# Expert rows added into one row per token by the scatter, in a mixture-of-experts layer on one core

### Which function is being tuned?

```python
def _expert_ffn(t, idx, wts, w1, w3, w2):
    ...                                     # rows of t sorted by expert into blocks
    def expert_block(args):
        xb, e = args
        return (jax.nn.silu(xb @ w1[e]) * (xb @ w3[e])) @ w2[e]

    yb = lax.map(expert_block, (buf.reshape(n_blocks, EXPERT_BLOCK, d), block_expert))
    y_rows = yb.reshape(-1, d)[dest] * wts.reshape(-1)[order][:, None].astype(t.dtype)
    return jnp.zeros_like(t).at[tok].add(y_rows)

def _moe(t, w_router, router_bias, w1, w3, w2):
    idx, wts = _route(t, w_router, router_bias)   # two experts of one group, weights that sum to 1
    return _expert_ffn(t, idx, wts, w1, w3, w2)
...
# out = _rmsnorm(x + gate * _moe(...), final_norm_w)
```

### What does the change do?

The routing weights are brought into the order of the slots by a second one-hot product (`wonep`, `wtab`, `wcol`), and VectorE applies gate and weight in one instruction as a unit leaves PSUM. The buffer has one row per token and is filled with zeros during the projections; the scatter adds (`compute_op`) to it. The two scatters of a pair of side-by-side units wait for each other (`beside`), so that no two adding scatters are on the way at once there. One row per token is read back. At the end the residual's first half stays in PSUM, and VectorE adds the row read back to it; TensorE adds the second half with an identity. The scaling of the one-hot matrix moves from ScalarE into the VectorE instructions that make `onep`.

```diff
...
+            if x[0:2] == ("gate", MIX_ORDER[1]) and x[2] < NCH:
+                sp.wait_ge(const_in, 16)
+                rows_of = ybuf.rearrange("(r p) (q n) -> r p q n", p=P, n=2 * P)[x[2]]
+                sp.dma_start(rows_of, CT[:, C_MASK:C_MASK + 2 * P].unsqueeze(1).to_broadcast([P, 4, 2 * P])).then_inc(rows_zero, 16)
...
@@ -703,8 +709,7 @@
             sp.wait_ge(y_out[h], last * 16 + 16)
             sp.sem_inc(rows_home, 1)
         for c in range(NCH):
-            sp.dma_start(gat[:, :, c, :], ybuf.rearrange("(k c p) n -> p k c n", k=2, p=P)[:, :, c, :]
-                         ).then_inc(gat_in[c], 16)
+            sp.dma_start(gat[:, c, :], ybuf[c * P:c * P + P, :]).then_inc(gat_in[c], 16)
...
@@ -1188,8 +1193,8 @@
             elif k0 == "tab":
 
                 b = claim(pe, s)
+                pe.wait_ge(oneb_ready, 1)
                 for i in range(8):
-                    pe.wait_ge(tab_ready, i + 1)
                     ins = mm(bk(b)[:, 0:NTAB], onep[:, i, :], oneb[:, i, :], i == 0, i == 7)
                 ins.then_inc(full[b], 1)
...
         act_turn(0, 1)
+        b = claim(pe, ("wtab",))
+        pe.wait_ge(wonep_ready, 1)
+        for i in range(8):
+            ins = mm(bk(b)[:, 0:NTAB], wonep[:, i, :], oneb[:, i, :], i == 0, i == 7)
+        ins.then_inc(full[b], 1)
         down(0, 0, 1, 16)
         up_and_gate(0, 1, 2, 16, True)
         tokens_in(0, 1)
...
-        for c in range(NCH):
-            b = 4 + c % 2
-            if c >= 2:
-                pe.wait_ge(xrow_ready, c - 1)
-            for k in range(4):
-                ins = nc.tensor.transpose(bk(b)[:, k * P:k * P + P], H[:, k, c * P:c * P + P], ID)
-            ins.then_inc(xrow_full, 1)
-        mm(bk(NCH - 1), ID, CT[:, C_GE:C_GE + S], True, True)
-        pe.wait_ge(dgw_ready, 1)
+        pe.wait_ge(xs_ready[0], n + 1)
+        pe.wait_ge(xs_ready[1], nh + 1)
         for c in range(NCH):
             for k in range(4):
                 mm(bk(c)[:, k * P:k * P + P], H[:, 4 + k, c * P:c * P + P], ID, k == 0, False)
+        pe.wait_ge(y_read[0], n + 1)
+        pe.wait_ge(y_read[1], nh + 1)
+        for c in range(NCH):
+            for k in range(4):
+                ins = nc.tensor.transpose(bk(LOW[c])[:, k * P:k * P + P], H[:, k, c * P:c * P + P], ID)
+            ins.then_inc(xrow_full, 1)
         for c in range(NCH):
             pe.wait_ge(gat_in[c], 16)
-            for k in range(2):
-                ins = mm(bk(c), dgw[:, k, c, :], gat[:, k, c, S:D], False, k == 1)
-            ins.then_inc(fin2_ready, 1)
+            mm(bk(c), ID, gat[:, c, S:D], False, True).then_inc(fin2_ready, 1)
...
-            elif k0 == "tab":
-                act.wait_ge(oneb_ready, 1)
-                for i in range(8):
-                    A(oneb[:, i, :], oneb[:, i, :], ACT.Copy, scale=QC[:, Q_DST + i:Q_DST + i + 1]).then_inc(*t(tab_ready))
...
-        for c in range(NCH):
-            act.wait_ge(xrow_full, c + 1)
-            A(Xr[:, 0:4, c, :], bk(4 + c % 2).rearrange("p (k n) -> p k n", k=4), ACT.Copy).then_inc(xrow_ready, 1)
...
-        def rows_out(h, count, full_at):
+        def rows_out(h, count, full_at, col):
 
             v.wait_ge(y_full[h], full_at)
             v.wait_ge(y_out[h], 16 * count)
-            TT(ysb[h][:, :], YB[h], G2[:, :], ALU.mult).then_inc(y_read[h], 1)
+            V_.scalar_tensor_tensor(ysb[h][:, :], YB[h], wcol[:, col], G2[:, :], ALU.mult, ALU.mult).then_inc(y_read[h], 1)
...
-                link(TT(onep[:, :, :], RW[:, R_IH:R_IH + BLK].unsqueeze(1).to_broadcast([P, 8, BLK]), hb(bpf[:, 0], BLK),
-                        ALU.is_equal))
+                for i in range(8):
+                    V_.tensor_scalar(onep[:, i, :], RW[:, R_IH:R_IH + BLK], bpf[:, 0, i:i + 1], QC[:, Q_DST + i:Q_DST + i + 1],
+                                     ALU.is_equal, ALU.mult).then_inc(*t(dve_c))
...
                 link(V_.reciprocal(sml[:, 2], sml[:, 2]))
                 for k in range(2):
                     link(TT(wts[:, k, :], wts[:, k, :], sml[:, 2], ALU.mult))
+                for i in range(8):
+                    k, c = divmod(i, NCH)
+                    V_.tensor_scalar(wonep[:, i, :], RW[:, R_IH:R_IH + BLK], bpf[:, 0, i:i + 1], wts[:, k, c:c + 1],
+                                     ALU.is_equal, ALU.mult).then_inc(*t(wonep_ready if i == 7 else dve_c))
...
+            elif k0 == "wtab":
+                job_full(v, s)
+                V_.tensor_copy(wcol[:, :], bk(b)[:, 0:NTAB]).then_inc(*t(wcol_ready))
+                t.settle()
 
...
         def rows_sum(c):
 
             v.wait_ge(gat_in[c], 16)
-            v.wait_ge(xrow_ready, c + 1)
-            f = fin[:, c, 0:S].rearrange("p (k n) -> p k n", k=4)
-            link(V_.scalar_tensor_tensor(f, gat[:, 0, c, 0:S].rearrange("p (k n) -> p k n", k=4), wts[:, 0, c:c + 1],
-                                         Xr[:, 0:4, c, :], ALU.mult, ALU.add))
-            V_.scalar_tensor_tensor(fin[:, c, 0:S], gat[:, 1, c, 0:S], wts[:, 1, c:c + 1], fin[:, c, 0:S], ALU.mult,
-                                    ALU.add).then_inc(fin_ready, 1)
+            v.wait_ge(xrow_full, c + 1)
+            TT(fin[:, c, 0:S], gat[:, c, 0:S], bk(LOW[c]), ALU.add).then_inc(fin_ready, 1)
...
-        for k in range(2):
-            ins = TT(dgw[:, k, :, :], CT[:, C_ID:C_ID + P].unsqueeze(1).to_broadcast([P, NCH, P]), hb(wts[:, k, :], P), ALU.mult)
-            ins.then_inc(*t(dgw_ready if k else dve_c))
-        for c in range(NCH):
+        rows_sum(0)
+        rows_sum(1)
+        for c in range(2, NCH):
+            rows_norm(c - 2)
             rows_sum(c)
-            if c == 1:
-                rows_norm(0)
-        for c in range(1, NCH):
-            rows_norm(c)
+        rows_norm(NCH - 2)
+        rows_norm(NCH - 1)
...
             g_.sem_inc(idx_used, 1)
             G_.indirect_dma_start(out=row_half, in_=rows_[:, :], in_offset=None,
                                   out_offset=bass.IndirectOffsetOnAxis(ap=idx[:, 2 + h:3 + h], axis=0),
-                                  bounds_check=4 * S - 1, oob_is_err=False).then_inc(y_out[h], 16)
-
-        def rows_home_at(h, col, count):
+                                  bounds_check=2 * S - 1, oob_is_err=False, compute_op=ALU.add).then_inc(y_out[h], 16)
+
+        def rows_home_at(h, col, count, beside=None):
 
             g_.wait_ge(y_out[h], 16 * count - 16)
-            G_.tensor_copy(idx[:, 2 + h:3 + h], tabd[:, col]).then_inc(idx_ready[2 + h], 1)
+            G_.tensor_copy(idx[:, 2 + h:3 + h], tabt[:, col]).then_inc(idx_ready[2 + h], 1)
             g_.wait_ge(idx_ready[2 + h], count)
+            if beside is not None:
+                g_.wait_ge(y_out[1 - h], 16 * beside)
+                g_.sem_inc(idx_used, 1)
             g_.wait_ge(y_read[h], count)
             scatter(h, ysb[h])
...
+        g_.wait_ge(rows_zero, 16 * NCH)
...
                                 with g_.If(k < nh):
                                     if heavy:
-                                        rows_home_at(1, bass.ds(u * 2 + 1, 1), k + 2)
-                                    rows_home_at(0, bass.ds(u * 2, 1), u + 2)
+                                        rows_home_at(1, bass.ds(u * 2 + 1, 1), k + 2, u + 1)
+                                    rows_home_at(0, bass.ds(u * 2, 1), u + 2, k + 2 if heavy else None)
...
-    aps["ybuf"] = nc.dram_tensor("expert_rows", [2 * S, D], _mybir.dt.float32, kind="Internal").ap()
+    aps["ybuf"] = nc.dram_tensor("expert_rows", [S, D], _mybir.dt.float32, kind="Internal").ap()
...
```

More of the change, by code:

```diff
@@ L50 @@
 STRAIGHT = 4
+LOW = (4, 5, 6, 7)
 E0 = NE // 2
@@ L154, in timeline @@
     t += [("rtk", 6), ("ssq2",), ("rtk", 7), ("rt",)] + [("h2tr", c) for c in range(NCH)] + [("g2",), ("cnt",), ("pick", 0), ("bexp",), ("pick", 1),
-                                                                   ("up0",), ("tab",)]
+                                                                   ("up0",), ("tab",), ("wtab",)]
     return t
@@ L264, in bank_plan @@
             continue
+        elif k == "wtab":
+            b = 3
         else:
@@ L422, in build @@
     dg = [at("dg0", gf_at[0], [P, S]), at("dg1", gf_at[1], [P, S])]
-    Xr = at("Xr", 177344, [P, KD, NCH, P])
     G2 = at("G2", 193728 + C_MASK * 4, [P, S])
@@ L426, in build @@
     WR = at("WR", m0, [P, KD, NE]); m0 += 1024
-    um = at("um", m0, [P, UM_N]); m0 += up(UM_N * 4)
+    um = at("um", m0, [P, UM_N]); wcol = at("wcol", m0, [P, NTAB]); m0 += up(UM_N * 4)
     ru = at("ru", m0, [P, 2]); m0 += 32
     vrow = at("vrow", 193728 + (C_MASK + S) * 4, [P, 2, NTAB])
+    wonep = at("wonep", m0, [P, 8, BLK])
     swk = at("swk", m0, [P, KD, NE]); g16 = at("g16", m0, [P, 4, NCH, 16]); m0 += 1024
@@ L467, in build @@
     assert m0 <= 177344, m0
-    gat = at("gat", 0, [P, 2, NCH, D])
+    gat = at("gat", 0, [P, NCH, D])
     fin = at("fin", 32768, [P, NCH, D])
@@ L472, in build @@
     rs3 = at("rs3", 69632, [P, 5, NCH])
```

(23 more changed lines are left out.)

### What did one profiled run look like?

One profiled execution on the slowest core, in us unless ns is written; L12 is line 12 of the kernel. 1 busy time (PEld: TensorE's weight loads), 2 busy tenths in 40 slices (PEclk: granted clock), 3 DMA queues, 4 the chain that ended last, 5 costly groups with the idle time before them and its releaser, 6 DMA issues.

```text
span 1127.4 us, 16338 instructions
## 1 busy us (share of the span) xinstructions
PE 1073.5 (95%) x5795; PEld 685.6 (61%) x5795; DVE 561.6 (50%) x1007; ACT 321.2 (28%) x563; POOL 176.4 (16%) x255
## 2 busy tenths in 40 slices
PE   6999999999999999999999998999999999979985
PEld 4788888888777778777888875333333333323333
DVE  5777777666766778775644546121211121111214
ACT  4543222226444554433533342000000000000003
POOL 0000020001110324553000100222221121211220
PEclk9999999999999999999999999999999999999999
DMA  9522756550111222332322889999999999999975
GB/s 376 215 94 82 281 175 244 204 168 20 57 57 56 76 75 94 113 113 80 108 94 76 331 350 366 369 427 423 424 424 422 426 424 425 426 426 424 425 316 231
DMA packets 41996, 279.53 MB, mean 248 GB/s; under 512 B 7802, under 2 KB 8186, under 8 KB 30144
## 3 DMA queue, kind: packets, MB, share of 16 engines
q1 hardware_dynamic: 34496, 264.68, 58.5%
q0 software_dynamic: 7424, 13.80, 3.6%
HBM read 273.84 MB, written 13.40 MB: 255 GB/s over the span
## 4 chain that ended last, share of the span: by engine, by line
PE 75%; DMA 16%; DVE 5%; ACT 2%; issue 1%; SPq 0%; DVEq 0%; POOL 0%; POOLq 0%; ACTq 0%
PE psum L719 71%; DMA ering<-in_wb 6%; DMA ering<-in_wa 4%; DMA ada<-in_adaw 2%; PE psum L1069 2%; DMA xr<-token_rows,idx 2%; PE psum L735 1%; DMA gat<-expert_rows 1%; PE psum L759 1%; DMA WV<-in_wv 1%; DVE ring_lo L1597 0%; DVE amx L1884 0%; DVE sc L1873 0%; DVE orow L2198 0%; DMA expert_rows<-ysb,idx 0%
## 5 line engine op out<-in xcount | busy, mean ns | idle before, releaser
L719 PE MATMUL psum<-ering,xs 128*64 128x512 f32 x1056 | 238.6, 603 | 18.9 <-DMA ering<-in_wb 10.2
L719 PE MATMUL psum<-Hhi,ring_hi 128*128 128x512 f32 x472 | 188.1, 399 | 0.2
L719 PE MATMUL psum<-Hlo,ring_hi 128*128 128x512 f32 x472 | 185.4, 393 | 0.2 <-DVE Hlo L1597 0.2
L719 PE MATMUL psum<-Hhi,ring_lo 128*128 128x512 f32 x472 | 183.4, 391 | 0.0
L719 PEld LDWEIGHTS psum<-ering,xs 128*64 128x64 f32 x1056 | 75.5, 138 | 160.4 <-issue 141.3
L1597 DVE TENSOR_TENSOR ring_lo<-ring,ring_hi 128x1024 fp32r<-128x1024 f32 x87 | 106.9, 1229 | 98.2 <-ACT ring_hi L1283 96.8
L1597 DVE TENSOR_TENSOR sg<-sg,psum 128x256 f32<-128x256 f32 x66 | 27.8, 421 | 235.1 <-ACT sg L1283 234.0
L719 PE MATMUL psum<-ering,at 128*64 128x512 f32 x528 | 119.5, 598 | 2.2 <-ACT at L1283 2.0
L1283 ACT ACTIVATE ring_hi<-ring 128x1024 fp32r<-128x1024 f32 x87 | 92.2, 1060 | 67.6 <-DMA ring<-in_stream 46.2
L719 PEld LDWEIGHTS psum<-Hhi,ring_hi 128*128 128x128 f32 x472 | 88.9, 188 | 20.3 <-issue 1.0
L719 PEld LDWEIGHTS psum<-Hhi,ring_lo 128*128 128x128 f32 x472 | 88.5, 188 | 19.7
(11 more groups left out here) (358 smaller groups left out, 1416.9 us busy)
## 6 DMA issues: line engine op xcount, KB each, us to landing
ering<-in_w SPq DMA_DIRECT2D x28, 2048.0 KB, 21.7
ering<-in_wb SPq DMA_DIRECT2D x28, 2048.0 KB, 27.8
ering<-in_wa SPq DMA_DIRECT2D x28, 2048.0 KB, 22.7
ring<-in_stream SPq DMA_DIRECT2D x87, 512.0 KB, 4.2
ada_ring<-in_stream SPq DMA_DIRECT2D x32, 512.0 KB, 3.7
ada<-in_adaw SPq DMA_DIRECT2D x4, 2048.0 KB, 10.8
Am<-decay_rows POOLq DMA_DIRECT2D x8, 512.0 KB, 4.5
gat<-expert_rows SPq DMA_DIRECT2D x4, 1024.0 KB, 7.9
```

The costliest lines, as they stand in the source:

```text
L719: return nc.tensor.matmul(out, lhsT, rhs, start=start, stop=stop)
```

### How long did it take before?

| | |
|---|---|
| time, median of 3 runs | 1129.3 us (1127.78 to 1132.78) |
| the profiled execution: its time / its span | 1129.25 us / 1127.4 us |
| PE (TensorE) busy | 1073.5 us, 95% |
| DVE (VectorE) busy | 561.6 us, 50% |
| POOL (GpSimd) busy | 176.4 us, 16% |
| TensorE clock granted, mean | 0.992 |
| chain that ended last | PE 75%, DMA 16%, DVE 5%, ACT 2% |
| DMA, mean of the whole span | 248 GB/s |
| scatters of expert rows | 33, 8.1 us median from issue to landing |
| read-back of expert rows | 4 of 1024 KB, 7.9 us median from issue to landing |

### Did it help?

Slower: a run takes 2.3% more time than it did.

The changed kernel took 1155.7 us, the median of 4 runs (1154.23 to 1157.85); the kernel before took 1128.54 us beside it. The ratio is 1.0232, with an interval of 1.0212 to 1.0251: slower by about 27 us, and outside the stated range.

The account below looks back on a forecast made before the run. The prediction took the kernel from about 740 us to the last expert unit as bound by the expert-weight stream. It summed -3.7 (end) + 2 (start) + 7 (stream) + 1 (last scatter) = +6.3 us, giving 1135.5 us, range 1124 to 1144.

Parts of the forecast that it names:

- latency of one scatter counts little: Expert stage, from about 740 us to the last expert unit: bytes and engine time count, one scatter's latency little; no size.
- The load on the DMA engines: In the weight stream: the adding scatter reads each destination row before writing; up to 11 us more, taken as 7 us.
- Start and end: Before the first slots are freed for weights, about 2 us added; at the kernel's end, 3.7 us saved.
- The second table's cost: At the start: eight extra TensorE matmuls for the row weights' table shift the weight stream by about 2 us.
- VectorE's eight instructions for it: At the start, for the row weights' table: eight extra VectorE instructions add about 0.3 us.
- The end: Read-back of four 1 MB pieces becomes four of 512 KB; VectorE's four blocks then queue; 3.7 us saved.
- The direction: Whole kernel: slower, by +6.3 us; slower by over 0.5% was given a chance of 0.55.

### Why was the prediction wrong?

The main cause of the 27 us is the adding scatter itself, together with the wait that the change puts between the two scatters of a pair of side-by-side units. Put back to a plain scatter, with the pair's rows in a buffer of their own and no wait, the kernel took 1128.6 us, the same as the kernel before. (It leaves out the sum of a token's two rows and reads back no rows of the second buffer; all else of the change is in place.) With the adding and no wait it took 1145.6 us; with the wait and a plain scatter 1135.7 us; with both 1155.7 us.

- **The step that failed: "latency of one scatter counts little".** The forecast took the expert stage as bound by the weight stream, so it priced bytes and left a scatter's time to landing out of the sum. It was bound by the weights and TensorE nearly equally: before, TensorE was busy 378 of the 400 us from 700 to 1100 us and waited 16.7 us for weights. The scatter's landing is in a loop: VectorE cannot write the next result before the last scatter has landed, TensorE's next product waits for that write to free PSUM, and GpSimd issues the next gather behind the scatter. Before, landing took 8.1 us and the loop fitted a unit of 11.6 us. The adding scatter takes 11.4 us to land, and 1.61 us to issue for 1.02 us, and the loop takes about 13 us (one of them: issue at 844.50, the next issue at 858.32, the next at 871.61). The gathers, issued on the same queue, landed after 10.4 us for 8.4 us. VectorE's waits for a scatter to land rose from 19.6 us in 3 places to 164.2 us in 18. Not all of that reached TensorE, but the slack was gone.
- **The term that was missing: the pair's wait.** The forecast did not price it at all. With a plain scatter it costs 7.1 us, with the adding one 10.1 us, since the second scatter then starts a whole landing later (12.1 us for 3.43 us, at one pair) and holds up GpSimd's next gather too. In the changed kernel TensorE waited 30.1 us for gathered rows, where it had waited 1.0 us, and once 12.3 us for the result buffer; it waited for no weights any more. The gathers were slow where they left close behind an adding scatter: from 730 to 1085 us, 19 of 27 left within 4 us of one and landed after 10.3 to 12.8 us, the other eight after 7.8 to 9.6 us. In the kernel before, 28 of 29 left 7 us or more behind a scatter; with the adding and no pair wait, 22 of 28 left 4 us or more behind one, and TensorE's wait for rows was 2.4 us. So the two costs meet in the gathers; that this is why they add up to more together (27.1 us for 16.9 and 7.1) is argued, not shown. After such waits the granted clock was 0.72 on average over the next product, and 16 matmuls took 5.00 us for 3.65 us.
- **The load on the DMA engines was sized about right.** The forecast was 7 us of up to 11. The adding scatter held the engines 11.2 us longer in the 400 us from 700 to 1100 us. With a plain scatter and no wait, extra copies of 4.9 MB on the weights' queue, which hold the engines about as long, cost 6.4 to 7.9 us. The copies went on another queue than the scatters, so this is a size for the adding's load, not an exact share; the other 9 to 10 us of its 16.9 are not isolated by a run of their own. The trace of the kernel with adding and no pair wait shows where it is longer than with a plain scatter: the result buffer's wait of TensorE (8.2 us for 2.4), the gathers' rows (2.4 us for 1.1), the last scatter (4.73 us for 2.76), and TensorE's own busy time (1076.6 us for 1070.8, at a mean granted clock of 0.986 for 0.993). With the copies the busy time rose too (1078.2 us), so what of it belongs to load and what to landing is open.
- **Start and end came out as forecast.** The second table's cost was taken as 2 us and is 2.6 us; VectorE's eight instructions for it, taken as 0.3 us, run for 2.14 us, most of it beside TensorE's work on the first table. The end was taken as 3.7 us shorter; with a plain scatter the stretch from the last matmul of the units to the end of the span was 22.8 us against 26.4 us, 3.6 us shorter, and 24.7 us with the adding one, whose last scatter lands after 4.90 us for 3.42 us. So all the rest of the change is worth nothing that the runs can tell: 2.6 us lost and 3.6 us won.
- **The direction was right, the size was not:** 6 us forecast and 27 us measured, because the sum priced the stream by bytes alone and had no term for the loop or the pair's wait.

On the landing under load: the Trainium skill, in "DMA: Bandwidth & Descriptors", section "Queues, rings and completion order", says that a DMA engine takes turns between its queues packet by packet. The traces fit this, though they do not show the turns: a plain scatter landed 8.1 us after its issue beside the weight stream, and 3.42 us after it when the stream was over; an adding one 11.4 us and 4.90 us. The same page, under "Rules for kernel authors", says that an accumulating DMA reads its destination and writes it later with nothing that holds the bytes between, and that one must wait for the earlier one's semaphore. No run here put two adding scatters on the same rows at once.

The wait need not stand where the change puts it, though. The two units of a pair read the same ring slot, so they are of one expert, and a token's two experts differ: the rows of a pair do not meet. What must be kept apart are scatters of different experts, before and behind the pair. No run here tried that order. In the kernel with two buffers and no wait, the second scatter of a pair left 3.4 us behind the first and landed after 14.3 to 15.3 us, so an order without the wait has a cost of its own.

### What carries over to other kernels?

When two engines are near their limits in turn, a transfer's latency must be checked against the loop that it closes: write of the tile, issue, landing, next write. Here 3 us more to landing took the loop from under a unit's time to over it. An accumulating scatter brings a second cost with it, the order of all scatters that may meet in a row; ask first which scatters can meet in a row at all, and price the order by the landing time, in each place where the engine that issues it also issues something that others need. Here 3.6 us won at the end did not pay for latency in a loop of 33 turns.

### What did the runs show of the hardware that was not expected?

- An adding indirect scatter of up to 128 rows of 2 KB takes 1.61 us on GpSimd, for 1.02 us, and lands about 3.3 us later beside the weight stream (11.4 us for 8.1 us, by the median) and 1.5 to 2.0 us later as the last scatter, when the stream is over (4.90 us for 3.42 us, 4.73 us for 2.76 us).
- The GpSimd queue's packets rose from 7424 to 9664 with the adding scatter and its share from 3.6% to 4.9% of the span, but its bytes stayed at 13.80 and 13.81 MB, and the HBM read of 271.74 MB is the same with the plain and the adding scatter. So what the adding reads of its destination is not in the byte counts of the profile; its cost shows in the packets, the share, the issue and the landing.
- A gather landed later when it left close behind an adding scatter on the same queue: in the changed kernel, from 730 to 1085 us, after 10.3 to 12.8 us within 4 us of one, and after 7.8 to 9.6 us otherwise.
